# Another rank-26 scheme of products and weight sums in the FFN up-projections

## The diff under test

The lists of the scheme are replaced: another order of the products and of the weight blocks that they read, another set and order of the sums, and two changed entries of the moving sums. The number of products (26), of sums (18 entries, 11 of two blocks and 7 of one) and of moving sums (20) stays, as do the moving operand and the bank of each product and `RANK_TERMS`. In the old scheme one buffer (14) is read by sums only; in the new one every buffer is read by a product, and two tests for that case go. In the old scheme the first sum writes buffers 4 and 14 and the sixth writes buffer 1; in the new scheme the first writes buffers 0 and 1. In both, buffer 1 (block 17) is last read by the 25th product.

```diff
 RANK_PRODUCTS = (
-    (25, 2, ('v', 0, 0), 'turns', True),
-    (31, 4, ('x', 1, 1), 3, True),
+    (19, 2, ('v', 0, 0), 'turns', True),
+    (22, 4, ('x', 1, 1), 3, True),
     (13, 0, ('v', 1, 0), 4, True),
-    (29, 5, ('x', 2, 0), 'turns', False),
-    (21, 5, ('v', 2, 0), 3, False),
-    (27, 8, ('v', 5, 0), 4, False),
-    (28, 8, ('v', 6, 0), 'turns', False),
-    (16, 9, ('x', 0, 0), 3, False),
-    (22, 10, ('v', 7, 0), 4, False),
-    (24, 11, ('v', 8, 0), 'turns', False),
-    (25, 12, ('v', 10, 0), 3, False),
-    (18, 11, ('v', 9, 0), 2, True),
-    (23, 7, ('v', 11, 0), 'turns', False),
-    (31, 13, ('v', 12, 0), 3, False),
-    (21, 14, ('x', 3, 1), 2, False),
-    (20, 15, ('v', 14, 0), 'turns', False),
-    (29, 16, ('v', 19, 0), 3, False),
-    (26, 3, ('v', 4, 0), 5, True),
-    (16, 18, ('x', 0, 0), 'turns', False),
-    (27, 14, ('v', 15, 0), 3, False),
+    (24, 5, ('x', 2, 0), 'turns', False),
+    (26, 6, ('v', 2, 0), 3, False),
+    (27, 7, ('v', 5, 0), 4, False),
+    (29, 8, ('v', 6, 0), 'turns', False),
+    (28, 7, ('x', 0, 0), 3, False),
+    (25, 6, ('v', 7, 0), 4, False),
+    (31, 9, ('v', 8, 0), 'turns', False),
+    (20, 10, ('v', 10, 0), 3, False),
+    (30, 9, ('v', 9, 0), 2, True),
+    (23, 5, ('v', 11, 0), 'turns', False),
+    (22, 11, ('v', 12, 0), 3, False),
+    (29, 13, ('x', 3, 1), 2, False),
+    (24, 12, ('v', 14, 0), 'turns', False),
+    (16, 14, ('v', 19, 0), 3, False),
+    (21, 3, ('v', 4, 0), 5, True),
+    (19, 15, ('x', 0, 0), 'turns', False),
+    (27, 13, ('v', 15, 0), 3, False),
     (8, 0, ('v', 18, 0), 5, False),
-    (19, 15, ('v', 9, 0), 'turns', False),
-    (22, 18, ('v', 13, 0), 3, False),
+    (18, 16, ('v', 9, 0), 'turns', False),
+    (26, 17, ('v', 13, 0), 3, False),
     (6, 0, ('v', 17, 0), 4, True),
-    (17, 6, ('v', 16, 0), 'turns', False),
+    (17, 18, ('v', 16, 0), 'turns', False),
     (15, 0, ('x', 3, 0), 2, True),
 )
 
 RANK_SUMS = (
-    ('add', ((4, 2, 10), (14, 5, 13),), 0, 0),
-    ('add', ((8, 1, 20), (9, 6, 30),), 1, 0),
-    ('sub', ((2, 8, 9), (10, 10, 11),), 0, 0),
-    ('add', ((15, 25, 18),), 3, 0),
-    ('add', ((5, 13, 18), (13, 14, 25),), 3, 0),
-    ('add', ((1, 1, 13),), 0, 0),
-    ('add', ((7, 17, 20),), 6, 0),
-    ('sub', ((11, 11, 23), (12, 14, 26),), 7, 0),
-    ('sub', ((0, 12, 21), (3, 15, 28),), 8, 0),
-    ('add', ((6, 9, 24),), 2, 0),
-    ('sub', ((2, 4, 7), (8, 10, 14),), 0, 0),
-    ('add', ((9, 12, 18),), 11, 1),
-    ('add', ((13, 3, 11), (15, 4, 12),), 0, 4),
-    ('sub', ((5, 25, 19), (11, 29, 20),), 13, 6),
-    ('sub', ((3, 0, 27), (4, 7, 29),), 14, 0),
-    ('sub', ((13, 27, 7),), 14, 0),
-    ('sub', ((12, 0, 4),), 0, 7),
-    ('sub', ((0, 23, 28), (6, 30, 29),), 17, 9),
+    ('add', ((0, 2, 10), (1, 5, 13),), 0, 0),
+    ('add', ((2, 1, 16), (3, 6, 17),), 1, 0),
+    ('sub', ((4, 8, 9), (5, 10, 11),), 0, 0),
+    ('add', ((6, 19, 20),), 3, 0),
+    ('add', ((7, 13, 18), (8, 14, 19),), 2, 0),
+    ('add', ((9, 9, 18), (10, 13, 20),), 3, 0),
+    ('sub', ((11, 11, 23), (12, 12, 26),), 6, 0),
+    ('sub', ((13, 14, 21),), 3, 0),
+    ('sub', ((14, 4, 7), (15, 10, 14),), 0, 0),
+    ('add', ((2, 4, 23), (4, 12, 30),), 9, 0),
+    ('add', ((3, 3, 11), (6, 4, 12),), 0, 2),
+    ('sub', ((8, 7, 19), (10, 15, 29),), 11, 5),
+    ('sub', ((11, 16, 19), (13, 20, 26),), 12, 7),
+    ('add', ((0, 7, 27),), 13, 0),
+    ('sub', ((3, 18, 0),), 10, 0),
+    ('add', ((2, 0, 27),), 13, 0),
+    ('add', ((10, 16, 17),), 14, 0),
+    ('add', ((1, 13, 1),), 0, 0),
 )
 
 RANK_MOVING = (
...
-    ('neg', ('v', 3, 0), ('v', 9, 0)),
+    ('add', ('v', 3, 0), ('v', 9, 0)),
...
-    ('sub', ('v', 13, 0), ('v', 15, 0)),
+    ('neg', ('v', 13, 0), ('v', 15, 0)),
 )
...
-RANK_LAST_USE = [max([at + 1 for at, entry in enumerate(RANK_PRODUCTS) if entry[0] == RANK_BUFFERS + buffer], default=0) for buffer in range(RANK_BUFFERS)]
+RANK_LAST_USE = [max(at + 1 for at, entry in enumerate(RANK_PRODUCTS) if entry[0] == RANK_BUFFERS + buffer) for buffer in range(RANK_BUFFERS)]
...
                     for buffer in RANK_SUM_AGAIN[at]:
-                        if j > 1 and RANK_LAST_USE[buffer]:
+                        if j > 1:
                             pool.wait_ge(r_product, rank_done(n, j - 1, RANK_LAST_USE[buffer] - 1))
-                        if j == 1:
+                        else:
                             keep, q = [nq for nq, place in SUM_PLACE.items() if place == buffer // 2][0]
                             pool.wait_ge(q_product, product_done(0, b, {1: 5, 2: 6, 3: 7, 4: 3}[keep], q))
```

## The computation

```python
D_FF = 2816
def conv_ffn(x, w_in, conv_w, conv_b, w_out):          # ffn0, ffn1
    h = causal_dwconv(x @ w_in, conv_w, conv_b)
    gate, val = h[..., :D_FF], h[..., D_FF:]
    return (jax.nn.gelu(gate) * val) @ w_out

def _conv_ffn(h, w_up, conv_w, conv_b, w_down):        # ffn2, ffn3
    u = _dwconv(h @ w_up, conv_w, conv_b)
    gate, val = jnp.split(u, 2, axis=-1)
    return (jax.nn.gelu(gate, approximate=True) * val) @ w_down
```

## Baseline

| | |
|---|---|
| median of 3 runs | 3269.72 us (3268.9 to 3274.88) |
| the profiled execution, its own time | 3274.88 us, span 3273.2 us |
| TensorE matmul busy | 3189.1 us, 97% of the span |
| TensorE weight load busy | 2564.1 us, 78% |
| VectorE busy | 1902.6 us, 58% |
| GpSimd busy | 1548.7 us, 47% |
| ScalarE busy | 1076.3 us, 33% |
| mean granted clock of TensorE | 0.991 |

### Its profile

The page is one execution under the profiler, slowest core; times in us unless marked ns, Lnnn a source line. Parts: engine busy times, 40 slices in busy tenths (PEclk is TensorE's granted clock), DMA queues, the critical chain, the costliest instruction groups (busy, mean ns, idle before and its releaser), DMA issues.

```text
span 3273.2 us, 49903 instructions
## 1 busy us (share of the span) xinstructions
PE 3189.1 (97%) x16674; PEld 2564.1 (78%) x16674; DVE 1902.6 (58%) x3860; ACT 1076.3 (33%) x2383; POOL 1548.7 (47%) x1383
## 2 busy tenths in 40 slices
PE   8999999999999999999999999999999999999998
PEld 7787888867777788886446888868888688778887
DVE  6676667455555566746446555466663634476754
ACT  3533333123332233313326343123331334223322
POOL 4343887323221388742001444448873431468843
PEclk9999999999999999999999999999999999999999
DMA  3223222211111222221210111222222111222231
GB/s 137 79 84 123 78 85 103 81 56 59 59 52 39 97 78 96 91 97 46 70 46 27 65 58 58 78 78 93 96 97 77 66 58 65 78 78 84 97 103 52
DMA packets 68767, 250.60 MB, mean 77 GB/s; under 512 B 7568, under 2 KB 7568, under 8 KB 68544
## 3 DMA queue, kind: packets, MB, share of 16 engines
q1 hardware_dynamic: 68544, 247.72, 21.8%
HBM read 245.59 MB, written 2.10 MB: 76 GB/s over the span
## 4 chain that ended last, share of the span: by engine, by line
PE 90%; DVE 4%; ACT 2%; issue 2%; POOL 1%; DMA 0%; DVEq 0%; SPq 0%; ACTq 0%; POOLq 0%
PE psum L2665 28%; PE psum L2711 27%; PE psum L774 6%; PE psum L2602 5%; PE psum L2896 4%; PE psum L2193 3%; PE psum L1726 3%; PE psum L1753 2%; PE psum L2218 1%; PE psum L806 1%; PE psum L2908 1%; PE psum L1780 1%; PE psum L844 1%; ACT scratch L1440 1%; PE psum L828 1%
## 5 line engine op out<-in xcount | busy, mean ns | idle before, releaser
L3766 POOL TENSOR_TENSOR scratch<-scratch 128x512 f32<-128x512 f32 (+1 forms) x440 | 467.6, 1073 | 152.0 <-PE psum L2711 82.6
L2665 PE MATMUL psum<-scratch 128*128 128x256 f32 (+2 forms) x2080 | 511.9, 384 | 13.0 <-issue 13.0
L2665 PEld LDWEIGHTS psum<-scratch 128*128 128x128 f32 x2080 | 397.6, 191 | 74.2 <-issue 14.5
L3506 DVE TENSOR_TENSOR scratch<-scratch,psum 128x256 f32<-128x256 f32 (+2 forms) x720 | 299.5, 422 | 226.8 <-PE psum L2665 208.1
L2711 PE MATMUL psum<-scratch 128*128 128x256 f32 (+2 forms) x1856 | 414.3, 381 | 0.2
L2711 PEld LDWEIGHTS psum<-scratch 128*128 128x128 f32 x1856 | 352.3, 190 | 52.2 <-issue 1.6
L3474 DVE SCALAR_TENSOR_TENSOR psum<-scratch,params,psum 128x256 f32<-128x256 f32 (+2 forms) x704 | 312.4, 485 | 50.3 <-ACT psum L3082 50.3
L2984 ACT ACTIVATE scratch<-psum 128x256 f32<-128x256 f32 (+2 forms) x216 | 82.5, 385 | 555.2 <-PE psum L2711 532.1
L3706 POOL TENSOR_TENSOR scratch<-w_ring 128x512 f32<-128x512 f32 (+2 forms) x56 | 69.8, 1246 | 404.2 <-PE psum L2711 194.5
L3102 ACT ACTIVATE scratch<-psum 128x256 f32<-128x256 f32 (+2 forms) x320 | 123.3, 385 | 418.3 <-PE psum L2665 414.6
L2711 PE MATMUL psum<-acts,scratch 128*128 128x256 f32 (+2 forms) x976 | 223.2, 384 | 4.9 <-DVE stream L3338 3.8
(11 more groups left out here) (541 smaller groups left out, 5997.1 us busy)
## 6 DMA issues: line engine op xcount, KB each, us to landing
w_ring<-units SPq DMA_DIRECT2D x335, 512.0 KB, 3.5
scratch<-units SPq DMA_DIRECT2D x128, 512.0 KB, 4.3
residual<-x_t SPq DMA_DIRECT2D x4, 528.0 KB, 6.4
out_t<-residual SPq DMA_DIRECT2D x2, 512.0 KB, 3.4
out_t<-residual SPq DMA_DIRECT2D x1, 768.0 KB, 4.4
params<-cols SPq DMA_DIRECT2D x1, 568.5 KB, 11.1
out_t<-residual SPq DMA_DIRECT2D x1, 256.0 KB, 3.3
gate_w_sb<-gate_w SPq DMA_DIRECT2D x1, 96.0 KB, 10.6
```

Source lines behind the costliest of these rows:

```text
L2665: mm = nc.tensor.matmul(PS[:, bank, 0:H], weights(q), moving(q), start=(opens and q == 0), stop=(q == 1), skip_group_check=True)
L3506: v.tensor_tensor(row, row, PS[:, rank_bank(j, at), 0:H], ALU.add if sign > 0 else ALU.subtract).then_inc(r_later, 1)
L3766: g.tensor_tensor(blocks([RANK_BUFFERS + o for o, _, _ in sums]), blocks([a for _, a, _ in sums]), blocks([e for _, _, e in sums]), ALU.ad ...
```

## Measured

New time over old: 1.0627, so slower.

The changed kernel takes 3475.68 us (3473.47 to 3478.61) against 3269.64 us: ratio 1.0627, 95% interval 1.0609 to 1.0645, about 206 us slower. The profiled execution has a span of 3477.1 us against 3273.2 us, and a mean granted clock of TensorE of 0.971 against 0.991.

The account below looks back on a forecast made before the run. The prediction took TensorE to set the pace in the up stages, with GpSimd just inside it. It summed 3270 + 133 (hand-over waits) - 5 (first bodies) + 20 (low clock) = 3418 us, range 3385 to 3475 us.

Parts of the forecast that it names:

- TensorE sets the pace in the up stages: Up stages: 26 products of 0.89 us make a 23.14 us body; GpSimd's sums take about 19.7 us; neither gets more work.
- The waits at the hand-over: Start of a body: TensorE waits 2.1 us at product 1, 1.2 at product 2, 0.4 at product 6; 133 us in all.
- the third wait: Product 6 of a body after a hand-over: TensorE waits 0.4 us for GpSimd's sums, which then stay ahead.
- The low clock behind the waits: After hand-over gaps: a slow TensorE stretch in part of the 36 bodies, about 1 us each, estimated at 20 us in all.
- The first body of each stage gives back 5 us: Stage starts: the first body no longer waits for its first sum, which saves about 5 us in all.
- The way to the other side: Body boundaries: sums get ahead after all, only the first bodies' waits go, time 3265 us; chance of faster 0.03.

## Afterwards

### Why the prediction was right about the hand-over and 58 us short in its sum

The main cause of the measured 206 us is one dependency: in the new scheme GpSimd's first sum of a body refills buffer 1, which product 25 of the body before still reads, so that GpSimd can't run ahead across the boundary of two bodies, and TensorE starts 36 bodies (2 to 10 of each of the four stages) with a wait and, in 32 of them, goes on at half its clock for some microseconds. With only the last sum moved from buffer 1 to buffer 13, the changed kernel took 3293.16 us instead of 3475.68; the old kernel with only that wait added took 3467.19 us instead of 3270.79.

The forecast was 3418 us, 3385 to 3475; the measured 3475.68 us lies at the upper end, 0.7 us above 3475. Step by step:

- **TensorE sets the pace in the up stages, with 26 products of 0.89 us, and GpSimd needs about 19.7 of the 23.14 us of a body.** This held. Neither engine got more work: GpSimd was busy for 1547.0 us after and 1548.7 before. What changed is when GpSimd may begin, and a slack of 3.4 us a body is of no use when the idle time lies ahead of the boundary: after the change GpSimd finishes early and waits 8.75 us.
- **The waits at the hand-over: 2.1 us for two sums, 1.2 for the next two, 0.4 at product 6, 3.7 us a body and 133 us in all.** The waits stand in the trace at 2.02 and 0.96 us; from the end of one product's slot to the start of the next it is 2.18 us (443.45 to 445.63) and 1.21 us (446.52 to 447.73). With idle matmuls in these gaps, so that the clock stays up, a body took 26.98 us against 23.14, 3.84 us more, and the kernel 3435.38 us, 142 us above the one with the hand-over mended (3293.16). In the kernel with idle matmuls the third wait stands too: product 6 starts at 447.47, 0.39 us behind the end of product 5's slot. The term was right to 7%.
- **The low clock behind the waits, put at 20 us for all bodies.** This term was mis-sized. The forecast let the low clock follow in part of the bodies, which at its 1 us each is 20 of the 36; the trace shows it behind 32, for instance at 0.51 of the full clock from 448 to 454 us, which is 1.2 GHz, with products of twice the length. Filling the gaps gave back 40 us (3475.68 to 3435.38), so about 1.3 us for each of the 32. It isn't more because in 23 of them the slow stretch is only about half as long as this one, and because the slow products hide the third wait: GpSimd catches up meanwhile. The Trainium skill, TensorE: Matmul & The Clock Gate (Part 1), says that a clock gate sets TensorE's clock by how busy the engine has been; by that rule idle matmuls in a gap keep the clock up, and the trace agrees: 1.00 from 445 to 454 us with them.
- **The first body of each stage gives back 5 us, since its first sum no longer waits for the last product ahead of it.** This step had the wrong sign, and it is the second mis-sized term. The waits that it meant did go, and they were more than 5 us: in the kernel before, TensorE waits 17.7 us at products 1 and 2 of the four first bodies (13.0 and 4.7; the profile names no releaser for the larger part), and after, products 1 to 5 in ffn0 follow without a gap. But more was lost. The early sums fall on VectorE's moving sums (the sums of activations that it makes at the start of a stage), whose pairs go from 1.32 to as much as 2.82 us; TensorE then waits 4.47 us for VectorE, does the 16 records behind it in 6.44 us instead of 3.72, and waits 3.89 us at product 6, while VectorE is still at its last moving sums and so late to the add that product 6 needs. Holding GpSimd back to the old moment took 3293.16 to 3273.21 us: with the hand-over mended, the early start cost 20 us where 5 us of gain was forecast. That two engines which don't wait for each other share something was left out. The Trainium skill, GPSIMD Engine Reference (Key points), says that GpSimd shares its SBUF interfaces with VectorE and contends with VectorE instructions that have two inputs in SBUF. The trace agrees: the moving sums, two SBUF inputs each, slow down, while VectorE's adds from PSUM stay at 422 ns on average in both kernels.
- **The way to the other side, sums that get ahead after all, at 3265 us.** It did not come about. The kernel in which they do get ahead shows what it would have been: 3293 us, not 3265, because the stage starts cost more.

The ledger by runs: 142 us for the waits at hand-overs, 40 us for the clock behind them, 20 us for the stage starts, and 2 us left between the mended kernel (3273.21) and the one before (3270.79), a ratio of 1.0008 with an interval that holds 1. The forecast had 133, 20 and -5, so that of the 58 us it fell short some 9 lie in the waits, 20 in the clock and 25 in the stage starts. The parts depend on the order in which they are taken out: the old kernel with the one wait added (3467.19 us) is only 8.5 us faster than the changed one, which has the early start as well, so that beside the unmended hand-over the early start may cost less than 20 us; no run shows it by itself there. With both mended, the changed order and the two changed moving sums cost nothing that can be measured.

### What to carry to other kernels

Where one engine prepares buffers for another in a ring, look at which consumer the first refill of a round waits for: the distance from that consumer to the round's end is the lead that the producer has, whatever its total slack is. A gap of two microseconds in TensorE should be priced with the slow matmuls that may follow it, here 40 us beside 142 us of waiting. And starting the prepared work earlier isn't free: where GpSimd and VectorE both read SBUF, an early start on one can delay the one that the critical path needs.

### What the runs showed of the hardware

- Gaps of 2.18 and 1.21 us, with one product of 0.89 us between them, took the granted clock from 1.00 to about 0.5 behind 32 of 36 hand-overs, though about 20 or more products in a row had run at full clock ahead of each. With the same gaps the slow stretch was long in 9, about half as long in 23 and absent in 4. With the gaps cut to 0.4 us or less by idle matmuls, the windows of the same stretch show 1.00.
- VectorE's sums of two SBUF inputs of 528 columns took 0.70 us alone and up to 1.80 us while GpSimd was adding. GpSimd's own two-block sums were slowed as well, four of them in 6.28 us at a stage's start, and stayed near 1.27 us in the bodies, where VectorE mostly reads PSUM.
